# Three moves in the orders of ScalarE and VectorE in a gated recurrence's projection phase

## What was changed

On ScalarE, the eviction of head 0's transposed key goes ahead of the eviction of attention's query block 1, and the square of head 3 goes ahead of the norm of head 2. On VectorE, the state updates of head 0 go ahead of head 3's scan (with the small copies and the subtraction that belong to it). The instructions are the same, and the lists of TensorE and GpSimd are untouched.

```diff
@@ act_p
                 decays(st, 1)
+                keys_t(st, 0)
                 queries_a(st, 1)
-                keys_t(st, 0)
                 log_f(st, 3)
@@ act_p
                 values_a(st, 3)
+                square(st, 3)
                 norm(st, 2)
-                square(st, 3)
                 norm(st, 3)
@@ dve_p
                 products(st, 2)
+                states(st, 0)
                 sums_of_log(st, 3)
-                states(st, 0)
                 masked(st, 1)
                 products(st, 3)
```

## The program it belongs to

```python
hn = _rmsnorm(x, mix_norm_w); proj = hn @ w_in        # 8 groups of 512 columns
aq, ak, av, ag, hq, hf, hi, hg = split(proj)
# attention branch: rotary on part of aq, ak; three dilated windows, merged by denominators
# recurrence branch, 4 heads of 128, chunks of 64 tokens:
f = lb + (1 - lb) * sigmoid(hf); k = 1 - f; q = silu(hq); v = hi
cum = cumsum(log(f)); last = cum[-1]                  # inside each chunk
q_dec = q*exp(cum); k_inv = k*exp(-cum); k_end = k*exp(last-cum)
o = tril(q_dec @ k_inv.T) @ v + q_dec @ state
state = exp(last)[..., None] * state + k_end.T @ v
y_hgrn = head_rmsnorm(o) * w * silu(hg)               # per head
x = x + concat(y_attn, y_hgrn) @ w_out;  out = _rmsnorm(x, final_norm_w)
```

## Baseline

| What | Value |
|---|---|
| time, median of 3 runs | 954.72 us (953.49 to 955.87) |
| time of the profiled execution | 956.59 us |
| its span, slowest core | 955.0 us |
| busy: PE, DVE, ACT, POOL | 847.5, 594.1, 606.9, 433.9 us |
| one block of the first phase (251.78 to 317.93 in the chain of waits) | 66.15 us |
| PE busy from 258 to 324 | 63.86 of 66 us, granted clock 1.00 |
| state updates of head 0 in that block (L966 x4) | 270.70 to 272.48 |
| scans of heads 0 to 3 in that block (L912) | 1.23, 1.54, 2.29, 1.22 us |
| `kinv` of head 2, of head 3 (L935) | 267.94 to 268.63; 273.06 to 274.75 |
| `kT` of head 1 (L748) | 268.23 to 268.80 |

### Its profile

The page is one execution under the profiler, slowest core; times in us unless marked ns, Lnnn a source line. Parts: engine busy times, 40 slices in busy tenths (PEclk is TensorE's granted clock), DMA queues, the critical chain, the costliest instruction groups (busy, mean ns, idle before and its releaser), DMA issues.

```text
span 955.0 us, 20336 instructions; the slowest of 8 cores (942.9 to 955.0 us)
## 1 busy us (share of the span) xinstructions
PE 847.5 (89%) x5792; PEld 455.9 (48%) x5792; DVE 594.1 (62%) x888; ACT 606.9 (64%) x966; POOL 433.9 (45%) x474
## 2 busy tenths in 40 slices
PE   2888989999999999999999787887798888899996
PEld 1344445445444444454454444554465565544443
DVE  5366385475475464653752522888876777787766
ACT  3455457466466565674574456988889889854444
POOL 5252355455366147255452464564686676500000
PEclk9999999999999999999999897988999999999999
DMA  9995523415215125124122456567775863689996
GB/s 186 175 212 130 142 67 106 116 45 147 70 58 165 45 73 150 38 89 144 40 73 57 117 144 178 100 143 166 208 190 152 191 163 81 192 233 309 301 324 252
DMA packets 126874, 137.85 MB, mean 144 GB/s; under 512 B 67120, under 2 KB 108848, under 8 KB 126256
## 3 DMA queue, kind: packets, MB, share of 16 engines
q1 hardware_dynamic: 106528, 107.85, 39.0%
q0 software_dynamic: 10112, 12.58, 8.3%
q10 hardware_dynamic: 10128, 16.12, 6.3%
HBM read 104.55 MB, written 42.47 MB: 154 GB/s over the span
## 4 chain that ended last, share of the span: by engine, by line
PE 61%; DVE 11%; ACT 10%; issue 10%; DMA 5%; ACTq 1%; POOL 1%; DVEq 1%; SPq 0%; another core or an unknown queue 0%; POOLq 0%
PE pp L473 25%; PE pO L1502 7%; PE pp L471 6%; PE pc L1449 6%; PE pc L1451 6%; DMA W_ak<-w_in 5%; PE psc L1471 4%; ACT P L1532 4%; DVE CUM L912 3%; ACT Pa L1532 1%; PE ptr L497 1%; DVE accF L1596 1%; DVE Y1b L1607 1%; DVE P L1579 1%; ACT E L733 1%
## 5 line engine op out<-in xcount | busy, mean ns | idle before, releaser
L1532 ACT ACTIVATE P<-psc 128x1024 bf16<-128x1024 f32 (+2 forms) x128 | 114.8, 955 | 17.3 <-PE psc L1471 17.1
L1067 POOL TENSOR_TENSOR qdec<-QS,E 128x512 bf16<-128x512 f32 x32 | 46.1, 1440 | 142.8 <-ACT E L736 106.9
L1471 PE MATMUL psc<-qTb,kTb 64*128 64x128 bf16 (+1 forms) x936 | 82.4, 290 | 25.9 <-ACT P L1532 15.5
L1502 PE MATMUL pO<-P,V 128*128 128x128 bf16 (+1 forms) x752 | 77.7, 250 | 11.2 <-ACT LNRb L1547 4.5
L1059 POOL TENSOR_SCALAR stB<-stS,gt 128x128 bf16<-128x128 f32 x96 | 56.3, 601 | 64.4 <-DVE stS L966 64.4
L904 DVE CAST Vt<-pp 128x512 bf16<-128x512 f32 x32 | 21.4, 686 | 102.1 <-PE pp L471 101.7
L1653 POOL TENSOR_SCALAR_AFFINE_SELECT P<-P 128x512 bf16<-128x512 bf16 x64 | 54.8, 861 | 61.9 <-ACT P L1532 61.9
L1075 POOL TENSOR_TENSOR yh<-Y,SG 128x512 bf16<-128x512 f32 x32 | 50.2, 1598 | 64.0 <-ACT SG L668 64.0
L1471 PEld LDWEIGHTS psc<-qTb,kTb 64*128 64x128 bf16 x936 | 43.3, 125 | 56.3 <-issue 51.0
L1502 PEld LDWEIGHTS pO<-P,V 128*128 128x128 bf16 x752 | 54.5, 105 | 32.8 <-issue 29.4
L1449 PE MATMUL pc<-WO,yT 128*128 128x512 bf16 x256 | 65.7, 379 | 0.0
(11 more groups left out here) (154 smaller groups left out, 1910.4 us busy)
## 6 DMA issues: line engine op xcount, KB each, us to landing
zt<-x SPq DMA_DIRECT2D x32, 512.0 KB, 11.9
out<-zt SPq DMA_DIRECT2D x32, 512.0 KB, 11.8
xt<-x ACTq DMA_DIRECT2D x24, 512.0 KB, 6.2
V<-v_scr SPq DMA_DIRECT2D x14, 768.0 KB, 9.1
v_scr<-vst SPq DMA_DIRECT2D x32, 192.0 KB, 1.9
qk_scr<-qst SPq DMA_DIRECT2D x32, 128.0 KB, 2.4
qk_scr<-kst SPq DMA_DIRECT2D x32, 128.0 KB, 2.3
yh_scr<-yh SPq DMA_DIRECT2D x32, 128.0 KB, 5.3
```

What stands on the lines that cost most here:

```text
L1471: ins = e.matmul(out=like(t[:, hh, col:col + w], qs[1]), lhsT=kTb[s % 2][hp, ks], rhs=query_ap(qTb[s % 2], hh * 64, *qs), start=True, stop ...
L1502: ins = e.matmul(out=out, lhsT=vb[:, hh * 64:hh * 64 + 128], rhs=like(prob(gp)[:, hh, col:col + w], dims), start=g in opens and n_ == 0, s ...
L1532: e.activation(out=cols_of(prob(g)[:], g), in_=cols_of(psc[ring_of_unit[g] % 2][:], g), func=AF.Exp, scale=0.125).then_inc(s_exp, 1)
```

## Forecast, written ahead of the run

TensorE was taken as the limit in the projection phase. Per block, 1.3 us of later transpose less 0.4 us for the square makes 0.9, times eight 7 us slower: 962 us, range 953 to 968, slower at 0.65.

## Measured

Run time went up by 1.4%.

The kernel takes 968.51 us after the change (965.98 to 970.70, 4 runs) beside 955.30 us before it in the same session (953.49 to 955.92): ratio 1.0141, 95% interval 1.0105 to 1.0176. It is 13.2 us slower. That is the forecast direction, but nearly twice the forecast 7 us, and half a microsecond beyond the range. Some executions fall into a slower state of the chip (in the second session 2 of 23 of the kernel before, 4 of 12 with the key eviction alone, 1 of 12 with the square alone); medians are over all executions of a kernel, ratios over the others.

A forecast was written before the change was run, and what follows sets the result against it.

The forecast's parts named there:

- the square: ScalarE's square of head 3, ahead of head 2's norm: TensorE's 0.40 us wait per block should be returned.
- the delay: State updates ahead of head 3's scan: head 2's key eviction 2.9 us later, head 3's transpose on TensorE 1.3 us later.
- the wait for the first key: TensorE's 0.53 us ahead of head 1's transpose: no gain, since head 2's transpose must still wait for its conditions.
- GpSimd's decayed query: Head 2's query on GpSimd, following the state copies, would fall on VectorE's scan of head 3 and add 1.1 us.
- the sum that turned idle time into cost: TensorE, per block: transpose 1.3 us later, nothing behind gives time back, less 0.4 for the square: 0.9 us lost.
- the forecast's factor of eight: The loss of 0.9 us per block was counted in all eight blocks of the projection phase, 7 us.

## Review

### Why the prediction got the direction and only half the size

**The main cause of the loss.** VectorE's state updates of head 0, put ahead of head 3's scan, made ScalarE late in copying head 2's transposed key out of the only transpose bank. TensorE then stood 2.06 us ahead of head 3's transpose, and behind that rest its clock fell from 2.4 to 1.2 GHz for the next projection (granted clock 0.51; 3.57 instead of 1.89 us). With eight otherwise useless matmuls in the wait, the transpose started at the same point of the block and the projection took 1.89 us again; the kernel took 962.7 us, 0.63% above the kernel before instead of 1.41%. More than half of the loss, 7.4 of 13.2 us, is the clock; from the first to the last block's start, on the mean of the eight cores, it is 10.3 of 13.0 us. The rest there, 2.7 us, is the delay of the transpose less what the square gives back.

With the state updates moved alone it took 970.5 beside 957.0 us, so the loss comes with this move. The two moves on ScalarE together gave back only 0.15% of the time beside it, which the intervals do not tell from nothing, where the square alone gave 0.49% (952.7 beside 957.0 us): in the six blocks between the first and the last, on eight cores, the slow stretch behind the wait came in 46 of 48 cases with all three moves and in 29 of 48 with the state updates alone.

**Right: the wait for the first key would come back.** The forecast was that the 0.53 us saved ahead of head 1's transpose would be lost ahead of head 2's. With that eviction moved alone the time was 0.9996 of the time before (interval 0.9986 to 1.0005), and 0.59 us stood ahead of head 2's transpose.

**Right, and undersized: the square.** The forecast took 0.40 us per block. Alone it brought the kernel from 957.0 to 952.7 us, and the sum starts 0.55 us earlier in its block.

**Right in kind, oversized: the delay.** The forecast had the key eviction 2.9 us later and the transpose 1.3. They were 2.6 and 0.97 us later. The scan started 1.7 us later, near the 1.8 of the forecast, but GpSimd's decayed query fell on a four-column sum (0.9 us longer) and not on the scan (1.1 expected). Here the Trainium skill, "GPSIMD Engine Reference", section "1. Specifications", says that GpSimd shares its SBUF interfaces with VectorE and contends with its instructions of two SBUF inputs; the sum of 1.06 instead of 0.16 us beside `qdec` agrees.

**Wrong: the sum that turned idle time into cost.** The forecast counted the transpose as "1.3 us later, although TensorE reached it earlier and stood", and then let everything behind it keep its length: 1.3 - 0.4 = 0.9 us a block. It had seen that TensorE would stand and did not ask what rest of that length does to TensorE's speed. On core 3 the block read went from 66.2 to 68.2 us: 0.97 for the delay, 1.68 for the slow projection (3.57 - 1.89), less 0.55 for the square, is 2.10. The clock term is the largest, and it was missing: taken at nothing, without a reason. Nor does the wait stand in all eight blocks, as the forecast's factor of eight has it. In the first block after the change no core waits over 1.3 us ahead of a transpose, and in the last one TensorE waited long for a key already before the change (4.91 us on core 3). In the six blocks between, 6 x 2.1 is 12.6 us, near the measured 13.2. That the forecast of 7 us came out at half the loss is luck in part. Its own terms, as measured and without the clock, make 6 x (0.97 - 0.55) = 2.5 us: 0.4 us a block where it had 0.9, and six blocks where it had eight.

The trace of before held a warning that could have been used. The block read has three short waits, 0.53, 1.10 and 0.40 us, with the granted clock at 1.00. But in the first block core 0 waited 2.90 us for a square, and behind that wait the granted clock was 0.50 and a projection took 3.10 instead of 1.89 us (timeline and window of core 0 before the change):

```profile
83.99 0.45 PE L550 MATMUL pa<-SQ,onesb 128*128 128x512 bf16 x1 [2.90 <-ACT SQ L755]
...
85.14 3.10 PE L473 MATMUL pp<-hnT,W_G 128*128 128x512 bf16 x8
```

```profile
84.40:87.40 3.00, 3.00 (x15) 1.62 (x15) 1.62 (x3) 1.80 (x3) 0.00 (x0) 0.50 0.62 176
```

The change gathered the first two waits and a delay into one of 2.06 us, between the 1.10 us behind which the clock had held in the block read and the 2.90 us behind which it had fallen.

**Still open.** The kernel with the wait filled is 6.0 us above the kernel before, while its stretch from the first to the last block's start is only 2.7 us longer; where all of the other 3 us lie wasn't settled. What decides whether the clock falls behind a given wait wasn't either. Nor was it shown apart from the rest what GpSimd's query on the four-column sum costs, as no kernel moved it.

### What to carry to other kernels

When a new order makes the limiting TensorE wait longer at one place than before, add up more than the waits: look at the granted clock behind each, also behind the longest waits elsewhere in the trace, and add the slow stretch to the sum. Count the blocks in which the wait stands. An update that frees a bank early is worth its place only if what it pushes back, here a scan that three engines wait behind, has slack of that length. Move one of several reorderings at a time: the square alone was worth 0.5%, hidden here under a loss three times as large.

### What the runs showed of the hardware that was not expected

- A rest of TensorE of 2.06 us was followed by 0.7 us at a granted clock of 1.00 and then by about 3.5 us at 0.51. Here the fall comes behind the rest. In the last block before the change, in a rest of 4.91 us that ended at 533.98 on core 3, it came within it: the granted clock was 1.00 from 529.0 to 532.6 and 0.51 from there.
- The same rest does not always bring it: in the kernel with the state updates moved alone, a wait of 2.06 us was followed by a projection of 1.89 us, and one block later a wait of 2.07 us by one of 3.58. In the whole change core 3 was spared once too, behind a wait of 2.00 us that ended at 143.86. What decides between them was not settled.
- Shorter waits close together were followed by a fall too: before the change core 3 waited 1.34, 0.28 and 1.06 us between 81 and 85 us, and the granted clock was 0.50 from 85.5 to 88.9. No run takes these waits apart.
- Eight added matmuls of 128x512 in each block made a kernel that is bound by TensorE faster, 962.7 us beside 968.5.
- A VectorE sum of four columns took 1.06 instead of 0.16 us beside a GpSimd product of two float32 operands, and three GpSimd state copies took 2.73 instead of 1.76 us beside the scan. In the first case the GpSimd product kept its 1.27 us, and the sum ended with it, at 275.87 and 275.86; in the second the scan kept its 1.22 us.
